# Modulation product and sum fused on VectorE, and another order of the first loads

## The chip, the cores and the metric

The kernel runs on one core of a Trainium2 chip. The metric is the device time of one execution in microseconds (us), taken as the median of several runs. Engines are called by short names: PE is TensorE (matrix products), PEld its weight loads, DVE is VectorE, ACT is ScalarE, POOL is GpSimd, and SP is SyncE, which here only issues transfers.

## The reference, cut to what matters

The program is a four-layer transformer (`first_block`) whose result goes into a two-layer one (`second_block`), whose feed-forwards and mixers are scaled and shifted by `m` and `mc`. All data are float32, the sequence is 256 tokens of width 1024, the feed-forward width is 2816.

```python
def first_block(x, ...):
    for i in range(DEPTH):                       # 4 layers
        x = x + 0.5 * swiglu(rmsnorm(x, ffn1_norm[i]), ffn1_w_gu[i], ffn1_w_down[i])
        x = x + mixer(i, x)                      # delta rule, stick breaking, sparse attention, delta rule
        x = x + 0.5 * swiglu(rmsnorm(x, ffn2_norm[i]), ffn2_w_gu[i], ffn2_w_down[i])

def second_block(x, c, ctx, c_ctx, mod_w, mod_b, ...):
    for i in range(DEPTH_2):                     # 2 layers
        m  = jnp.split((jax.nn.silu(c)     @ mod_w[i] + mod_b[i])[:, None, :], N_MOD, axis=-1)
        mc = jnp.split( jax.nn.silu(c_ctx) @ mod_w[i] + mod_b[i],              N_MOD, axis=-1)
        ...
```

The part that the change touches is `silu(c) @ mod_w` and `silu(c_ctx) @ mod_w`: two vectors of 1024 times a matrix of 1024 x 9216 for each of two layers. The kernel computes it as products and sums of rows while the first block runs, since it depends on nothing in it.

## The kernel before, in words

**Order of the work.** `op_list` (L32) gives the operations one after the other: `ffn1_0`, `mix_0`, `ffn2_0`, `ffn1_1`, `mix_1` and so on. Each engine has its own program that walks this list, and the engines meet through semaphores. The order on each engine is written out by hand, so an instruction that waits holds up all that stands behind it on its engine.

**Weights.** The weights come in 540 pieces of 128 x 2048 float32 (1024 KB). SP loads them in order into three slots of `raw`. For each piece ACT writes a rounded copy `w_hi` (`hi`), DVE writes the remainder `w_lo = raw - w_hi` (`lo`, L1698), and PE multiplies with three matrix products per block (`products`, L542 to L544): high by high, low by high, high by low. A slot of `raw` comes free when `lo` is done, a slot of `w_hi` and `w_lo` when PE is done with the piece (`w_used`). `split_to(n)` in the ACT and DVE programs stands for "do `hi` (or `lo`) for all pieces up to n".

**A feed-forward operation** has 33 pieces and 11 steps (`STEPS`). Step s multiplies the normalised input by two pieces (`gate_up`), ACT takes `silu` of the gate, DVE multiplies it with the other half (`gated`, L1772 to L1774), PE transposes the product (`turn_hid`, L639), ACT and DVE split that into high and low (`hid_hi`, and `hid_low` at L1778), and PE multiplies by the third piece (`down`). `down` of step s - 1 stands behind `gate_up` of step s in PE's order. Before a mixer the last `turn_hid` and the last `down` stand earlier among the products of the last step than before another feed-forward. At an operation's opening PE turns the tokens (`turn`, L595, with the identity matrix from `const`), ACT scales and rounds them (`turned_high`), and DVE forms the remainder (`turned_low`, L1726).

**The modulation** runs inside the seven feed-forward operations of `MOD_OPS`: `ffn1_0`, `ffn2_0`, `ffn1_1`, `ffn2_1`, `ffn1_2`, `ffn2_2`, `ffn1_3`. There are 72 pieces of 1024 KB, and 92 jobs: the first 20 pieces serve both vectors, the other 52 one. POOL loads a piece into one of two buffers (L2462), multiplies 128 x 2048 numbers by the vector in `m_rows` (L2473), and ACT sums the two halves of that product, each with one 128 x 1024 activation that also writes its sum (`modulation`, L1248 in ACT's program and L2453 in POOL's). ACT takes up to two jobs of a step ahead of `silu_gate` and a third at the step's end.

```python
nc.gpsimd.tensor_tensor(halves(m_prod[:, g % 2, :]), halves(m_raw[:, m % 2, :]),
                        m_rows[:, w, :].unsqueeze(1).to_broadcast([P, 2, D]), ALU.mult).then_inc(mod_products, 1)
...
ins = fn(v, v, ACT.Copy, accum_out=der[:, l, w, j:j + 1])
```

**The start.** SP issues the vectors `vec` (402.5 KB), the tokens `x` (1024 KB), all constants `const` (2176 KB, of which the first 64 KB are the identity), a row of weights `row` (512 KB), and then the pieces. `LOADS` is 3: PE, ACT and POOL wait for the first three of these together.

## Time and profile before

| | |
|---|---|
| three runs | 3728.39, 3732.11, 3737.72 us |
| median | 3732.11 us |
| the profiled execution | 3729.55 us, span 3727.4 us from the first to the last instruction |
| mean granted TensorE clock in it | 0.975 |

All times in the rows further down are of that one profiled execution and count from its first instruction. In a row of the timeline the first number is the start, the second the duration; where several instructions are merged (x12) it runs from the start of the first to the end of the last. The duration of a matrix product in a row holds its way through the pipeline, so that consecutive starts tell the pace. A bracket at the end of a row says how long the engine was idle before it and which instruction ended that.

### The profile page before, as it was taken

To read this page: it belongs to the slowest core of one execution; us is meant where nothing else is said; L and a number is where in the kernel's file an instruction comes from. 1 tells how busy PE (TensorE), PEld (TensorE's weight loads), DVE (VectorE), ACT (ScalarE), POOL (GpSimd) and SP (SyncE) were. 2 spreads that over 40 slices of the span, in tenths; PEclk is the share of its full clock that TensorE was granted. 3 is DMA by queue.
4 is the path that set the end of the run, shared out by engine and by line. 5 is a ranking of instruction groups with operands and counts; after the bars stand their busy time and mean duration, and the time that the engine had idled before them with its cause. 6 is when DMAs were issued, how large, how long until landed. Compare 5 with 4: busy or idle time off the path is not lost. (4 is left out here: it accounts for less than half of the span.)

```text
span 3727.4 us, 44764 instructions
## 1 busy us (share of the span) xinstructions
PE 3511.3 (94%) x18374; PEld 2976.0 (80%) x18374; DVE 2191.6 (59%) x2284; ACT 1872.3 (50%) x2398; POOL 584.6 (16%) x208
## 2 busy tenths in 40 slices
PE   7999899999899997699999999999999899999999
PEld 6888778888788876588878878888888678788887
DVE  4666566665566656656667665555455554545554
ACT  4664356654456563356554444555453444544443
POOL 1511114241033430134330100000000000000000
PEclk9999899999999998899999999999999999999999
DMA  6642146664276762276753135555454225454453
GB/s 248 226 154 74 56 181 223 217 237 159 108 268 240 271 231 102 106 267 247 265 209 126 46 127 189 181 177 192 173 181 161 77 103 190 170 182 153 162 205 128
DMA packets 89975, 653.54 MB, mean 175 GB/s; under 512 B 10032, under 2 KB 10032, under 8 KB 10928
## 3 DMA queue, kind: packets, MB, share of 16 engines
q1 hardware_dynamic: 78768, 573.10, 42.4%
q0 software_dynamic: 11008, 77.60, 5.8%
q8 instruction: 148, 2.42, 0.3%
q14 instruction: 51, 0.42, 0.0%
HBM read 649.61 MB, written 1.05 MB: 175 GB/s over the span
## 5 line engine op out<-in xcount | busy, mean ns | idle before, releaser
L1698 DVE TENSOR_TENSOR w_lo<-raw,w_hi 128x2048 fp32r<-128x2048 f32 x540 | 1391.0, 2581 | 671.0 <-ACT w_hi L1165 670.9
L1165 ACT ACTIVATE w_hi<-raw 128x2048 fp32r<-128x2048 f32 x540 | 1030.2, 1912 | 523.9 <-PE acc L544 371.3
L542 PE MATMUL wrk<-w_hi,h_hi 128*128 128x512 f32 (+1 forms) x2464 | 959.8, 390 | 34.6 <-DVE w_lo L1698 22.6
L544 PE MATMUL wrk<-w_hi,h_lo 128*128 128x512 f32 (+1 forms) x2464 | 943.8, 383 | 0.0
L543 PE MATMUL wrk<-w_lo,h_hi 128*128 128x512 f32 (+1 forms) x2464 | 942.1, 382 | 0.0
L542 PEld LDWEIGHTS wrk<-w_hi,h_hi 128*128 128x128 f32 x2464 | 464.8, 189 | 125.3 <-DVE w_lo L1698 29.0
L2473 POOL TENSOR_TENSOR arena<-arena,c 128x2048 f32<-128x2048 f32 x92 | 467.3, 5083 | 562.0 <-ACT arena L1165 531.5
L544 PEld LDWEIGHTS wrk<-w_hi,h_lo 128*128 128x128 f32 x2464 | 464.3, 188 | 92.0
L543 PEld LDWEIGHTS wrk<-w_lo,h_hi 128*128 128x128 f32 x2464 | 465.3, 189 | 84.9 <-issue 0.5
L542 PE MATMUL acc<-w_hi,hid_hi 128*128 128x512 f32 x1144 | 448.0, 392 | 2.9 <-DVE hid_lo L1778 2.8
L544 PE MATMUL acc<-w_hi,hid_lo 128*128 128x512 f32 x1144 | 445.4, 389 | 0.0
L543 PE MATMUL acc<-w_lo,hid_hi 128*128 128x512 f32 x1144 | 445.1, 389 | 0.0
L1165 ACT ACTIVATE hid_hi<-wrk 128x512 fp32r<-128x512 f32 x143 | 85.5, 598 | 466.7 <-PE wrk L639 466.7
L1165 ACT ACTIVATE arena<-wrk 128x256 f32<-128x256 f32 (+2 forms) x261 | 127.1, 488 | 305.9 <-PE wrk L544 170.7
L542 PEld LDWEIGHTS acc<-w_hi,hid_hi 128*128 128x128 f32 x1144 | 214.8, 188 | 49.1 <-issue 5.7
L544 PEld LDWEIGHTS acc<-w_hi,hid_lo 128*128 128x128 f32 x1144 | 214.7, 188 | 44.9
L543 PEld LDWEIGHTS acc<-w_lo,hid_hi 128*128 128x128 f32 x1144 | 214.9, 188 | 43.7
L1165 ACT ACTIVATE arena<-arena 128x1024 f32<-128x1024 f32 (+2 forms) x238 | 231.3, 979 | 26.8 <-DVE arena L2123 17.5
L1778 DVE TENSOR_TENSOR hid_lo<-wrk,hid_hi 128x512 fp32r<-128x512 f32 x143 | 98.4, 688 | 204.0 <-ACT hid_hi L1165 204.0
L542 PE MATMUL wrk<-h_hi,w_hi 128*128 128x256 f32 x596 | 178.1, 299 | 22.5 <-DVE h_lo L1729 12.0
L542 PE MATMUL acc<-h_hi,w_hi 128*128 128x256 f32 x576 | 170.3, 296 | 9.3 <-DVE w_lo L1698 8.9
L543 PE MATMUL wrk<-h_lo,w_hi 128*128 128x256 f32 x596 | 176.0, 295 | 0.0
(266 smaller groups left out, 3974.8 us busy)
## 6 DMA issues: line engine op xcount, KB each, us to landing
raw<-in_wts SPq DMA_DIRECT2D x540, 1024.0 KB, 4.8
arena<-in_mods POOLq DMA_DIRECT2D x72, 1024.0 KB, 5.2
const<-in_const SPq DMA_DIRECT2D x1, 2176.0 KB, 10.0
c<-in_bias POOLq DMA_DIRECT2D x8, 256.0 KB, 3.0
x<-in_x SPq DMA_DIRECT2D x1, 1024.0 KB, 5.3
c<-in_c SPq DMA_DIRECT2D x1, 1024.0 KB, 4.7
out<-x SPq DMA_DIRECT2D x1, 1024.0 KB, 3.9
row<-in_rows SPq DMA_DIRECT2D x1, 512.0 KB, 11.4
```

What stands on the lines that cost most here:

```text
L542: nc.tensor.matmul(o, l_h, r_h, start=first, stop=False, skip_group_check=True)
L543: nc.tensor.matmul(o, l_h, r_l, start=False, stop=False, skip_group_check=True)
L544: return nc.tensor.matmul(o, l_l, r_h, start=False, stop=last, skip_group_check=True)
L1165: return nc.scalar.activation(o, i, f, **kw)
L1698: tt(w_lo[:, ns % SLOTS, :], raw[:, ns % SLOTS, :], w_hi[:, ns % SLOTS, :].bitcast(F32), ALU.subtract).then_inc(lo_ready, 1)
L1778: tt(hid_lo[:, s % 2, :, :], wrk[:, use[name, f"t{s}"] % BANKS, :].rearrange("p (a b) -> p a b", b=T), hid_hi[:, s % 2, :, :].bitcast(F32) ...
L2473: nc.gpsimd.tensor_tensor(halves(m_prod[:, g % 2, :]), halves(m_raw[:, m % 2, :]), m_rows[:, w, :].unsqueeze(1).to_broadcast([P, 2, D]), A ...
```

## The change

1. A modulation job is now two DVE operations, `scalar_tensor_tensor` with `accum_out`: each multiplies 128 x 1024 numbers by the vector and writes the sum into `der`. POOL's product and ACT's sums are gone, and with them the semaphore `mod_products`. POOL still issues the loads of the pieces, each after the sum of the job that frees its buffer.
2. In a step DVE does the first job behind `hid_low` of the step before, ahead of the second `lo` of the step; the others at the end of the step.
3. SP loads the identity, the tokens, the vectors, then the first three pieces, then the rest of the constants with a semaphore of their own (`const_loaded`), and the row. Each engine waits for the rest of the constants ahead of the second operation.
4. In the first operation ACT scales three of the four groups of turned tokens ahead of the first piece, then the fourth, then the second and third piece. DVE does the same.

```diff
+            sp.dma_start(const[:, 0:P], const_d[:, 0:P]).then_inc(loaded, 16)
+            sp.dma_start(x[:], x_d[:]).then_inc(loaded, 16)
             sp.dma_start(vec[:], vec_d[:]).then_inc(loaded, 16)
-            sp.dma_start(x[:], x_d[:]).then_inc(loaded, 16)
-            sp.dma_start(const[:], const_d[:]).then_inc(loaded, 16)
-            sp.dma_start(row[:], rows_d[:, 0, :]).then_inc(row_loaded, 16)
...
-            load_all(0, ahead)
+            load_all(0, SLOTS)
+            sp.dma_start(const[:, P:NCONST], const_d[:, P:NCONST]).then_inc(const_loaded, 16)
+            sp.dma_start(row[:], rows_d[:, 0, :]).then_inc(row_loaded, 16)
+            load_all(SLOTS, ahead)
...
             def ffn(i, name, prm):          # ACT
-                split_to(ns + 1)
+                if i:
+                    split_to(ns + 1)
                 turned_high(i, 0, 0)
                 turned_high(i, 0, 1)
...
                 turned_high(i, 1, 0)
+                if i == 0:
+                    split_to(ns)
                 turned_high(i, 1, 1)
+                split_to(ns + 1)
                 split_to(ns + 2)
...
-                    for g in mine[:2]:
-                        modulation(g)
                     silu_gate(s, 0)
                     silu_gate(s, 1)
...
-                    for g in mine[2:]:
-                        modulation(g)
...
+            def modulation(g):              # DVE
+                m, w = MOD_JOBS[g]
+                l = 2 * m // (9 * KC)
+                dve.wait_ge(mod_landed[m % 2], 16 * (m // 2 + 1))
+                if g:
+                    dve.wait_ge(mod_sums, g)
+                for b in range(2):
+                    j = 2 * m + b - l * 9 * KC
+                    ins = stt(m_prod[:, b, 0:D], m_raw[:, m % 2, b * D:(b + 1) * D], 1.0, m_rows[:, w, :], ALU.mult, ALU.mult, accum_out=der[:, l, w, j:j + 1])
+                ins.then_inc(mod_sums, 1)
...
             def ffn(i, name, prm):          # DVE
...
+                if i == 0:
+                    split_to(ns)
+                    turned_low(i, 1, 1)
                 split_to(ns + 1)
...
                     split_to(ns + 3 * s + 1)
                     hid_low(s - 1)
+                    for g in mine[:1]:
+                        modulation(g)
                     split_to(ns + 3 * s + 2)
                     gated(s, 0)
                     gated(s, 1)
                     if s < STEPS - 1:
                         split_to(ns + 3 * s + 3)
+                    for g in mine[1:]:
+                        modulation(g)
...
                 for g in mod_jobs(name):    # POOL
                     m, w = MOD_JOBS[g]
-                    pool.wait_ge(mod_landed[m % 2], 16 * (m // 2 + 1))
-                    if g >= 2:
-                        pool.wait_ge(mod_sums, g - 1)
-                    halves = lambda a: a.rearrange("p (a b) -> p a b", b=D)
-                    nc.gpsimd.tensor_tensor(halves(m_prod[:, g % 2, :]), halves(m_raw[:, m % 2, :]),
-                                            m_rows[:, w, :].unsqueeze(1).to_broadcast([P, 2, D]), ALU.mult).then_inc(mod_products, 1)
                     if m + 2 < end and (g + 1 == len(MOD_JOBS) or MOD_JOBS[g + 1][0] != m):
-                        pool.wait_ge(mod_products, g + 1)
+                        pool.wait_ge(mod_sums, g + 1)
                         load(m + 2)
```

**Order of the instructions at the start, ACT.** These are the first rows of ACT's program; `h_hi` is the rounded tokens (four instructions a group), `w_hi` the rounded pieces. Before:

```order
L1162 ACT_TABLE_LOAD
L1165 ACTIVATE small<-vec 128x16
L1165 ACTIVATE w_hi<-raw 128x2048 x2
L1165 ACTIVATE h_hi<-acc,vec 128x128 x16
L1165 ACTIVATE w_hi<-raw 128x2048
```

And with the change:

```order
L1166 ACT_TABLE_LOAD
L1169 ACTIVATE small<-vec 128x16
L1169 ACTIVATE h_hi<-acc,vec 128x128 x12
L1169 ACTIVATE w_hi<-raw 128x2048
L1169 ACTIVATE h_hi<-acc,vec 128x128 x4
L1169 ACTIVATE w_hi<-raw 128x2048 x2
```

The first three groups of tokens have moved ahead of the first piece, and the second piece has moved behind the fourth group.

**Order in the last step of `ffn1_0`, DVE.** `hid_lo` is `hid_low`, the two instructions on `wrk,stat,arena` are `gated`, and `x<-acc,x` adds the operation's result to the tokens. Before:

```order
L1698 TENSOR_TENSOR w_lo<-raw,w_hi 128x2048 x2
L1778 TENSOR_TENSOR hid_lo<-wrk,hid_hi 128x512
L1698 TENSOR_TENSOR w_lo<-raw,w_hi 128x2048
L1772 SCALAR_TENSOR_TENSOR arena<-wrk,stat,arena 128x256 x2
L1778 TENSOR_TENSOR hid_lo<-wrk,hid_hi 128x512
L1698 TENSOR_TENSOR w_lo<-raw,w_hi 128x2048
L1859 SCALAR_TENSOR_TENSOR x<-acc,x 128x512 x2
```

And with the change:

```order
L1690 TENSOR_TENSOR w_lo<-raw,w_hi 128x2048
L1785 TENSOR_TENSOR hid_lo<-wrk,hid_hi 128x512
L1750 SCALAR_TENSOR_TENSOR arena,der<-arena,c 128x1024 x2
L1690 TENSOR_TENSOR w_lo<-raw,w_hi 128x2048
L1779 SCALAR_TENSOR_TENSOR arena<-wrk,stat,arena 128x256 x2
L1750 SCALAR_TENSOR_TENSOR arena,der<-arena,c 128x1024 x2
L1785 TENSOR_TENSOR hid_lo<-wrk,hid_hi 128x512
L1690 TENSOR_TENSOR w_lo<-raw,w_hi 128x2048
L1874 SCALAR_TENSOR_TENSOR x<-acc,x 128x512 x2
```

Two jobs of two operations each stand in the step now, one ahead of its second `lo`, one between `gated` and the last `hid_low`. Each of the seven operations has two jobs in its last step.

## Rows read from the trace of the kernel before

**Rows 1.** Busy time, share of the span, instructions of each engine (profile page, part 1).
```profile
PE 3511.3 (94%) x18374; PEld 2976.0 (80%) x18374; DVE 2191.6 (59%) x2284; ACT 1872.3 (50%) x2398; POOL 584.6 (16%) x208
```
**Rows 2.** Busy time by stretch: PE, PEld, DVE, ACT, POOL (instructions), clock, DMA share, GB/s.
```profile
63.91:80.68 16.77, 16.77 (x77) 13.90 (x77) 15.67 (x7) 8.45 (x7) 12.19 (x3) 1.00 0.78 311
2288.04:2304.81 16.77, 16.77 (x78) 13.90 (x77) 8.95 (x7) 8.97 (x7) 0.00 (x0) 1.00 0.54 188
```
**Rows 3.** Timeline of the start, engines PE, ACT and DVE.
```profile
11.72 2.82 PE L595 MATMUL acc<-const,x 128*128 128x128 f32 x12 [11.72 <-DMA const<-in_const]
...
16.18 1.91 ACT L1165 ACTIVATE w_hi<-raw 128x2048 fp32r<-128x2048 f32 x1 [4.26 <-DMA raw<-in_wts]
18.65 1.91 ACT L1165 ACTIVATE w_hi<-raw 128x2048 fp32r<-128x2048 f32 x1 [0.56 <-DMA raw<-in_wts]
20.47 3.18 ACT L1165 ACTIVATE h_hi<-acc,vec 128x128 fp32r<-128x128 f32 x12
...
24.73 4.48 DVE L1698 TENSOR_TENSOR w_lo<-raw,w_hi 128x2048 fp32r<-128x2048 f32 x2
27.07 0.79 PE L542 MATMUL wrk<-w_hi,h_hi 128*128 128x512 f32 x1 [12.52 <-DVE w_lo L1698]
...
28.09 0.63 PE L544 MATMUL wrk<-w_hi,h_lo 128*128 128x512 f32 x1
28.51 0.63 PE L542 MATMUL wrk<-w_hi,h_hi 128*128 128x512 f32 x1
...
32.41 1.14 ACT L1165 ACTIVATE h_hi<-acc,vec 128x128 fp32r<-128x128 f32 x4 [8.75 <-PE acc L595]
33.42 1.93 ACT L1165 ACTIVATE w_hi<-raw 128x2048 fp32r<-128x2048 f32 x1
...
34.95 0.39 PE L542 MATMUL wrk<-w_hi,h_hi 128*128 128x512 f32 x1
35.17 0.39 PE L543 MATMUL wrk<-w_lo,h_hi 128*128 128x512 f32 x1
```
**Rows 4.** Loads: transfer, queue, count, KB each, median us from issue to landing.
```profile
arena<-in_mods POOLq DMA_DIRECT2D x72, 1024.0 KB, 5.2
...
x<-in_x SPq DMA_DIRECT2D x1, 1024.0 KB, 5.3
```
**Rows 5.** PE waiting for `w_lo`: total, times, longest; stretches 500:1360, 1540:1600, 1720:1790.
```profile
PE wrk L542 <- DVE w_lo L1698: 4.8, 6, 1.2
...
PE wrk L542 <- DVE w_lo L1698: 1.7, 2, 1.2
...
PE wrk L542 <- DVE w_lo L1698: 1.9, 2, 1.4
```
**Rows 6.** Timeline, DVE and PE, openings of `ffn2_1` and (last row) `ffn2_3`.
```profile
1022.61 6.35 DVE L1698 TENSOR_TENSOR w_lo<-raw,w_hi 128x2048 fp32r<-128x2048 f32 x1 [0.62 <-ACT w_hi L1165]
1029.02 0.50 PE L542 MATMUL wrk<-w_hi,h_hi 128*128 128x512 f32 x1 [1.21 <-DVE w_lo L1698]
...
2213.07 2.29 DVE L1698 TENSOR_TENSOR w_lo<-raw,w_hi 128x2048 fp32r<-128x2048 f32 x1 [0.66 <-ACT w_hi L1165]
```
**Rows 7.** Timeline, ACT, DVE and PE, last step of `ffn1_0`.
```profile
201.09 0.60 ACT L1165 ACTIVATE hid_hi<-wrk 128x512 fp32r<-128x512 f32 x1 [3.90 <-PE wrk L639]
...
208.05 0.88 DVE L1772 SCALAR_TENSOR_TENSOR arena<-wrk,stat,arena 128x256 f32<-128x256 f32 x2 [2.23 <-ACT arena L1165]
208.98 0.66 PE L639 MATMUL wrk<-const,arena 128*128 128x128 f32 x4 [1.10 <-DVE arena L1772]
...
210.69 0.69 DVE L1778 TENSOR_TENSOR hid_lo<-wrk,hid_hi 128x512 fp32r<-128x512 f32 x1 [1.76 <-ACT hid_hi L1165]
211.53 0.47 PE L542 MATMUL acc<-w_hi,hid_hi 128*128 128x512 f32 x1 [0.50 <-DVE hid_lo L1778]
```
**Rows 8.** PE's waits over the span: total, times, longest.
```profile
PE wrk L639 <- DVE arena L1772: 4.4, 4, 1.1
```
**Rows 9.** Groups by line: shapes, count, busy us, mean ns, idle before.
```profile
L1956 DVE SCALAR_TENSOR_TENSOR arena<-arena 128x1024 f32<-128x1024 f32 x4 | 4.9, 1226 | 18.5 <-ACT arena L1165 18.5
L1165 ACT ACTIVATION_READ_ACCUMULATOR arena<-arena 128x1 f32 x184 | 34.8, 189 | 0.0
L2367 DVE RECIPROCAL small<-small 128x1 f32<-128x1 f32 (+1 forms) x24 | 3.7, 155 | 3.2 <-ACT arena L1165 3.0
```

More of the change, by code:

```diff
@@ L368, in build @@
         loaded = sem("loaded")
+        const_loaded = sem("const_loaded")
         hi_ready = sem("hi_ready")
@@ L391, in build @@
         mod_landed = [sem(f"mod_landed{q}") for q in range(2)]
-        mod_products = sem("mod_products")
         mod_sums = sem("mod_sums")
@@ L1154, in _ @@
             for i, (kind, name, prm) in enumerate(ops):
+                if i == 1:
+                    pe.wait_ge(const_loaded, 16)
                 if name not in INSIDE:
@@ L1246, in h_high @@
                     fn(h_hi[:, k, :], h[:, k, :], ACT.Copy).then_inc(h_hi_ready, 1)
-            def modulation(g):
-                m, w = MOD_JOBS[g]
-                l = 2 * m // (9 * KC)
-                act.wait_ge(mod_products, g + 1)
-                for b in range(2):
-                    v, j = m_prod[:, g % 2, b * D:(b + 1) * D], 2 * m + b - l * 9 * KC
-                    ins = fn(v, v, ACT.Copy, accum_out=der[:, l, w, j:j + 1])
-                ins.then_inc(mod_sums, 1)
             def ffn(i, name, prm):
@@ L1286, in hid_high @@
                     fn(hid_hi[:, s % 2, :, :], wrk[:, use[name, f"t{s}"] % BANKS, :].rearrange("p (a b) -> p a b", b=T), ACT.Copy).then_inc(hid_hi_ready, 1)
-                jobs = mod_jobs(name) if name in MOD_OPS else []
-                first = 2 if name in ROWS_IN else 1
-                share = lambda s: len(jobs) * max(s - first, 0) // (STEPS - 1 - first)
                 act.wait_ge(rstd_ready, 2 * before(i, "norm") + 2)
@@ L1295, in ffn @@
                 for s in range(1, STEPS):
-                    mine = jobs[share(s - 1):share(s)]
                     split_to(ns + 3 * s + 1)
@@ L1685, in _ @@
                     act.wait_ge(mod_sums, mods_before(i))
+                if i == 1:
+                    act.wait_ge(const_loaded, 16)
                 if name not in INSIDE:
@@ L1779, in hid_low @@
                        hid_hi[:, s % 2, :, :].bitcast(F32), ALU.subtract).then_inc(taken, 1)
+                jobs = mod_jobs(name) if name in MOD_OPS else []
+                first = 2 if name in ROWS_IN else 1
+                share = lambda s: len(jobs) * max(s - first, 0) // (STEPS - 1 - first)
                 gated(0, 0)
@@ L1784, in ffn @@
                 for s in range(1, STEPS):
+                    mine = jobs[share(s - 1):share(s)]
                     split_to(ns + 3 * s + 1)
                     hid_low(s - 1)
+                    for g in mine[:1]:
+                        modulation(g)
                     split_to(ns + 3 * s + 2)
@@ L2433, in _ @@
                     dve.wait_ge(mod_sums, mods_before(i))
+                if i == 1:
+                    dve.wait_ge(const_loaded, 16)
                 if name not in INSIDE:
@@ L2500, in _ @@
             for i, (kind, name, prm) in enumerate(ops):
+                if i == 1:
+                    pool.wait_ge(const_loaded, 16)
                 if kind == "gdn":
```

## The prediction

> **What bounds the kernel now.** I read the busy times first: PE works in 94% of the span, DVE in 59%, ACT in 50%, POOL in 16% [rows 1]. An average over stages says little, so I next read two steps of a feed-forward, one with modulation and one without, in the view by stretch. Both last 16.77 us and PE is busy in all of it, though POOL works 12.19 us in the first and nothing in the second [rows 2]. So inside a feed-forward PE sets the pace, modulation or not, and DVE has room: 8.95 us of 16.77 without modulation. What the change can move lies only where PE waits. I read the timeline of the start, PE's waits by what ended them, the openings of the operations and the last step of one. PE starts its products at 27.07 us, having waited 12.52 us for `w_lo` [rows 3]. In the openings of five feed-forwards with modulation it waits for `w_lo` again [rows 5]. In four last steps it waits for `gated`, 4.4 us in all, and briefly for `hid_lo` [rows 7, 8].
>
> **The start.** Before, PE turns tokens only when the whole of `const` is there, at 11.72. ACT puts the first two pieces (16.18 and 18.65) ahead of the tokens, and PE gets `w_lo` at 27.07 [rows 3]. Now step by step:
> - The tokens landed 5.3 us after they were issued, by about 6.5 us, with the vectors ahead of them [rows 4]. The same two loads with 64 KB of identity are there at about 6.7: a piece of 1024 KB takes 18.65 - 16.18 = 2.47 us, so 64 KB takes 0.15 us.
> - PE turns 12 blocks in 2.82 us, to 9.5. ACT follows after the first group (0.95 us) with its 12 instructions of 3.18 us, to 10.9.
> - The first piece lands at 6.7 + 2.5 = 9.2, so it is not late. `hi` takes 1.91, `lo` 4.48 / 2 = 2.24: PE starts at 15.1 and not 27.07.
> - From there to the fourth group's `turned_high` it was 32.41 - 27.07 = 5.34 us; then ACT needed 1.01 us until the next `hi` [rows 3]. In the new order the second piece stands behind that: 15.1 + 5.3 + 1.0 + 1.9 + 2.3 + 0.1 = 25.7 us until PE can use it. It used it at 34.95 before [rows 3]. The start therefore wins 9.2 us and not 12: a wait of about 2.5 us takes the place of part of the old one. The third piece follows directly, `hi` by 25.2 and `lo` by 28, needed at 31.1.
> - The rest of the constants and the row now stand ahead of the fourth piece in SP's queue: 2112 + 512 KB, about 6.3 us behind the third piece, at about 20.5; the fourth piece needs its slot from `lo` of the first (15.1) and lands by 23, and ACT, which has the statistics to do first, takes it near 31. No cost. If that cover went, PE would wait what the landing lacks.
>
> The lower bound of this term is 3.9 us: if the transfers shared the bandwidth instead of going in order, the first piece would be there no earlier than now (16.18), and the second `w_lo` at 31. The upper bound is 11.9, no second wait.
>
> **The openings.** A product on POOL stretches a `lo` that it overlaps: in the opening of `ffn2_1` the third piece's `lo` takes 6.35 us and PE waits 1.21 us for it and some 0.46 us for the next; in `ffn2_3`, at the same place and without modulation, it takes 2.29 and PE does not wait [rows 6]. With POOL's product gone and the DVE jobs starting no earlier than step 2, nothing stands there. Five openings (`ffn1_1`, `ffn2_1`, `ffn1_2`, then `ffn2_2`, `ffn1_3`) lose 4.8 + 1.7 + 1.9 = **8.4 us** [rows 5]. The bound below is 7.4, a fifth of a microsecond left at each.
>
> **The job on DVE.** No row shows this operation with a sum. The nearest is L1956, the same operation without a sum, two float32 sources in SBUF, 128 x 1024: 1226 ns [rows 9], and its successor can start some 50 ns earlier, as the 2.24 a piece against 2.29 shows [rows 3, 6]. Reading the sum costs ACT 189 ns, mostly overlapped, and a DVE operation on one column 155 ns [rows 9]. I take d = 2.5 us a job, between 2.3 (sum free) and 2.9 (sum never overlapped, at ACT's 189). DVE gains 92 x 2.5 = 230 us of work. In a step with two jobs that is 8.95 + 5.0 = 14.0 of 16.77 us: room. In the order within a step, a job behind `hid_low` ends 4 us ahead of when PE needs the `lo` behind it, and the second job ends about when the next `hi` does. The 92 products of POOL and 184 sums on ACT that go away cost PE nothing inside a step, and their removal gives nothing there.
>
> The new wait of DVE for a piece of the modulation has `lo` queued behind it. POOL reloads a buffer after the sum; issue to landing is 5.2 us [rows 4], and the same buffer is used again two jobs later, 16 us on average. Hidden; it would take landings three times as slow.
>
> **The last steps.** In `ffn1_0`, ACT's two jobs (4.2 us) stood ahead of `silu_gate`, so `gated` ended at 208.93, PE turned at 208.98 instead of 207.88, and took `hid_lo` at 211.53 [rows 7]. Now `hid_low` begins at 201.75 (`hid_hi` ends 201.69), job 1 at 202.4, `lo` behind it to 204.6 + d, `gated` to 205.5 + d, job 2 to 205.5 + 2d, the last `hid_low` and PE's start at 206.3 + 2d = **211.3**. The first wait shrinks (PE turns at 208.1), the second grows, and 0.2 us is left, four times [rows 8]: 0.9 us. At d = 2.3 it is 2.5 us won, at d = 2.9 2.3 us lost, and the sign turns at d = 2.6. Ahead of another feed-forward (three times) PE has 2.7 us more of `down` before it needs `hid_lo`, at 212.2 on this clock: no wait up to d = 2.95.
>
> **Sum.** 9.2 + 8.4 + 0.9 = 18.5 us off the profiled execution's 3729.55: 3711.0. The median of the runs stands 2.6 us higher; on its scale, **3713 us**. A measurement of this kernel can tell about 0.3% (11 us) from no change.
>
> **A rule that speaks against it.** L1956 reads two float32 sources in SBUF and takes 1226 ns for 1024 elements, the pace of `lo` with 2.29 us for 2048 [rows 6, 9]. The Trainium skill, Vector Engine (DVE) Microarchitecture Reference, section 7 (Points that are easy to get wrong), says that this operation with two SBUF sources that are not bf16 runs at half throughput, since both read ports are taken and none is left for reading the accumulator back. The row contradicts it for the form without a sum; no run here shows the form with one. By the row the sum is 3713, by the rule rival A's 3740.
>
> **Rivals.**
> - **A: the sum halves the pace of the job.** Then each operation costs what 2048 elements cost, 2.29 us [rows 6], d = 4.6. Steps still fit on the whole: 92 jobs stand in 61 steps, 1.5 a step, 8.95 + 6.9 = 15.9 of 16.77 us, two-job steps running over and recovering. The last steps don't: PE gets `hid_lo` at 206.3 + 9.2 = 215.5, 4.0 us later than before, four times, and 3.3 later than 212.2, three times: 25.9 lost against 17.6 won. That is 8 us slower than before, 3740. It decides from d = 4.0 on, 2 us an operation. For: sources and destination are all float32 in SBUF. Against: L1956, alike in all but the sum. 10%.
> - **B: the transfers of the start don't go in order**, or PE's pace falls again after the new wait (0.42 us a product at 28.09 to 28.51, 0.22 at 34.95 [rows 3]; nine products cost 1.8 us). At the bound of 3.9 us the sum is 13.2: 3719. For: PE began slowly after its 12.52 us of idling. Against: `x` landed in 5.3 us though `const` was issued right behind it. 9%.
> - **C: the openings keep their waits**, because `hi` or a landing is late next once `lo` is not. 8.4 less: 3722. For: ACT's `hi` ended each `lo`'s wait there by 0.62 us. Against: the last of [rows 6]. 5%.
>
> **How the numbers follow.** My forecast has 76%. It spans 3705 (d = 2.3, less second wait, a run at the low end of the three) to 3719 (d = 2.9, pace falling). The range reaches through B and C to 3724 and leaves out A and the tails. Faster by over 0.3% means below 3720.9: the forecast and B less their tails, 0.83. C and A, and those tails, lie within 0.3%: 0.14. Slower by over 0.3% (above 3743.3) takes d near 5: 0.03.
>
> **What would show it.** In the changed profile: PE's first 128 x 512 product near 15 us, a wait near 23 to 26 for the second `w_lo`; every `lo` of a feed-forward near 2.29 us; no PE wait for `w_lo` in the five openings; job operations of 1.2 to 1.3 us; in four last steps a PE wait of 1.3 us for `hid_lo` and one of 0.2 to 0.3 for `gated`; steps of 16.77 us. Job operations of 2 us or more, or steps above 16.8 us, would make the prediction wrong.

## The result, and the profile after

The changed kernel takes **3709.06 us** (median of 3698.44, 3709.01, 3709.11 and 3713.16), beside 3730.25 us for the kernel before in runs on the same chip; the ratio over all runs is 0.9931 [0.9915, 0.9947], that of the two medians 0.9943. In later runs on another occasion it was 3709.69 us beside 3733.74, 0.9945 [0.9933, 0.9957]. The forecast was 3713 us, with a range from 3705 to 3724. The median lies 4 us below the forecast; the execution that was profiled, 3698.44 us, lies 6.6 us below the range, and why it does is a question of its own, answered below.

| | before | after |
|---|---|---|
| the profiled execution, us | 3729.55 | 3698.44 |
| its span, us | 3727.4 | 3696.0 |
| mean granted TensorE clock | 0.975 | 0.979 |

Busy time, share of the span and instructions of each engine in the kernel after (profile page, part 1), the line that answers to [rows 1]:

```profile
PE 3494.8 (95%) x18374; PEld 2964.1 (80%) x18374; DVE 2235.1 (60%) x2652; ACT 1691.0 (46%) x2030; POOL 114.8 (3%) x116
```

POOL lost 470 us of work and ACT 181; PE has as many instructions as before. DVE took on the whole modulation and yet gained a mere 44 us. The groups by line of the kernel after (shapes, count, busy us, mean ns, idle before) say why:

```profile
L1690 DVE TENSOR_TENSOR w_lo<-raw,w_hi 128x2048 fp32r<-128x2048 f32 x540 | 1234.1, 2290 | 640.6 <-ACT w_hi L1169 640.5
...
L1750 DVE SCALAR_TENSOR_TENSOR arena<-arena,c 128x1024 f32<-128x1024 f32 x184 | 217.4, 1219 | 0.0
```

and a further row of the same groups:

```profile
L1750 DVE DVE_READ_ACCUMULATOR arena<-arena,c 128x1 f32 x184 | 15.3, 83 | 0.0
```

The 540 `lo` fell from a mean of 2581 ns (1391.0 us, the same group in the kernel before) to 2290 ns, 157 us less: DVE got most of the modulation's 217 us back because its `lo` no longer lie under POOL's products (how, the experiment on the openings shows). An operation with a sum takes 1219 ns, no more than L1956 without one [rows 9], and reading the sum takes DVE 83 ns.

**Start.** The timeline of the start of the kernel after (as [rows 3], with PE, ACT and DVE):

```profile
8.21 2.82 PE L597 MATMUL acc<-const,x 128*128 128x128 f32 x12 [8.21 <-DMA vec<-in_vec]
9.36 3.20 ACT L1169 ACTIVATE h_hi<-acc,vec 128x128 fp32r<-128x128 f32 x12 [0.96 <-PE acc L597]
...
12.37 1.99 ACT L1169 ACTIVATE w_hi<-raw 128x2048 fp32r<-128x2048 f32 x1
14.39 2.29 DVE L1690 TENSOR_TENSOR w_lo<-raw,w_hi 128x2048 fp32r<-128x2048 f32 x1 [0.67 <-ACT w_hi L1169]
...
16.74 0.80 PE L544 MATMUL wrk<-w_hi,h_hi 128*128 128x512 f32 x1 [5.71 <-DVE w_lo L1690]
...
21.84 1.14 ACT L1169 ACTIVATE h_hi<-acc,vec 128x128 fp32r<-128x128 f32 x4 [7.48 <-PE acc L597]
...
22.86 3.72 ACT L1169 ACTIVATE w_hi<-raw 128x2048 fp32r<-128x2048 f32 x2
...
27.16 0.79 PE L544 MATMUL wrk<-w_hi,h_hi 128*128 128x512 f32 x1 [2.62 <-DVE w_lo L1690]
...
28.18 0.63 PE L546 MATMUL wrk<-w_hi,h_lo 128*128 128x512 f32 x1
...
28.61 0.63 PE L544 MATMUL wrk<-w_hi,h_hi 128*128 128x512 f32 x1
```

The order of events is the one foretold, each late by a little: tokens are turned at 8.21, products start at 16.74, and PE stops again for the second `w_lo`, until 27.16. One event was not in the sum: behind that stop PE's products start 0.43 us apart (28.18 to 28.61) and not 0.23.

**Openings and last steps.** PE's waits over the span of the kernel after (total, times, longest):

```profile
PE wrk L544 <- DVE w_lo L1690: 13.9, 8, 5.7
...
PE acc L544 <- DVE hid_lo L1785: 4.5, 6, 0.9
```

Before, the same two waits were 24.3 us in 17 and 2.8 us in 6, and the one for `gated` [rows 8] 4.4 us; this last is gone from the list. In the stretches of [rows 5] no wait for `w_lo` is left. The last step of `ffn1_0` (timeline, DVE, the place of [rows 7]):

```profile
196.23 1.22 DVE L1750 SCALAR_TENSOR_TENSOR arena<-arena,c 128x1024 f32<-128x1024 f32 x1
197.37 0.08 DVE L1750 DVE_READ_ACCUMULATOR arena<-arena,c 128x1 f32 x1
197.37 1.22 DVE L1750 SCALAR_TENSOR_TENSOR arena<-arena,c 128x1024 f32<-128x1024 f32 x1
...
198.51 2.29 DVE L1690 TENSOR_TENSOR w_lo<-raw,w_hi 128x2048 fp32r<-128x2048 f32 x1
200.72 0.87 DVE L1779 SCALAR_TENSOR_TENSOR arena<-wrk,stat,arena 128x256 f32<-128x256 f32 x2
...
203.79 0.69 DVE L1785 TENSOR_TENSOR hid_lo<-wrk,hid_hi 128x512 fp32r<-128x512 f32 x1
```

One job takes 198.51 - 196.23 = **2.28 us** from its start to that of the next instruction: the accumulator is read while the next operation already runs (both at 197.37). PE's timeline of the same step:

```profile
201.65 0.66 PE L641 MATMUL wrk<-const,arena 128*128 128x128 f32 x4
...
204.62 0.47 PE L544 MATMUL acc<-w_hi,hid_hi 128*128 128x512 f32 x1 [0.93 <-DVE hid_lo L1785]
```

PE turns `gated` without waiting, and waits 0.93 us for `hid_lo`. Before it waited 1.10 and 0.50.

**Where the time went, operation by operation.** The time of an operation below runs from the start of the previous one's last update of `x` (for `ffn1_0` the start of the span) to the start of its own, read from the timelines. "Feed-forwards and rest" are all operations but the four mixers, `attn` and `conv`; behind the start of the last update some 5.6 us remain to the end of the span.

| us | before | before again | after | after again |
|---|---|---|---|---|
| `ffn1_0` | 219.99 | 220.39 | 213.09 | 213.30 |
| `ffn1_1` | 189.79 | 189.80 | 186.84 | 186.83 |
| `ffn2_1` | 188.74 | 188.68 | 186.48 | 186.50 |
| `ffn1_2` | 189.87 | 189.91 | 186.86 | 186.83 |
| `ffn2_2` | 188.75 | 188.66 | 186.50 | 186.48 |
| `ffn1_3` | 190.06 | 189.97 | 186.83 | 186.83 |
| `ffn2_3` (no modulation) | 186.52 | 186.49 | 186.46 | 186.54 |
| feed-forwards and rest | 2507.9 | 2509.4 | 2486.8 | 2487.1 |
| mixers, `attn`, `conv` | 1213.9 | 1216.6 | 1203.7 | 1215.1 |

The change makes the feed-forwards and the rest 21.1 us shorter, where 18.5 were predicted. Of these, 20.7 are in the seven operations with modulation. Another 0.6 are in `b0_ffn1`, which the change does not touch: it took 194.16 and 195.47 us in the two profiles of the kernel before and 193.58 with the change. The remaining 10 us of the first profiled execution come from operations that it does not touch.

### The profile page after: what moved, and what is told of

It reads as the page before. It is cut to its first block and busy times, and to the rows that moved or that the text cites. A ratio compares the mean times of both kernels' runs of the same rounds, so it can differ in the third digit from the quotient of the medians.

```text
span 3696.0 us, 44676 instructions
## 1 busy us (share of the span) xinstructions
PE 3494.8 (95%) x18374; PEld 2964.1 (80%) x18374; DVE 2235.1 (60%) x2652; ACT 1691.0 (46%) x2030; POOL 114.8 (3%) x116
## 3 DMA queue, kind: packets, MB, share of 16 engines
q8 instruction: 148, 2.42, 0.3%
## 5 line engine op out<-in xcount | busy, mean ns | idle before, releaser
L1690 DVE TENSOR_TENSOR w_lo<-raw,w_hi 128x2048 fp32r<-128x2048 f32 x540 | 1234.1, 2290 | 640.6 <-ACT w_hi L1169 640.5
L544 PE MATMUL wrk<-w_hi,h_hi 128*128 128x512 f32 (+1 forms) x2464 | 958.1, 389 | 24.3 <-DVE w_lo L1690 12.2
L1750 DVE SCALAR_TENSOR_TENSOR arena<-arena,c 128x1024 f32<-128x1024 f32 x184 | 217.4, 1219 | 0.0
L1169 ACT ACTIVATE arena<-wrk,stat 128x256 f32<-128x256 f32 x176 | 84.0, 477 | 212.9 <-PE wrk L546 212.8
## 6 DMA issues: line engine op xcount, KB each, us to landing
const<-in_const SPq DMA_DIRECT2D x1, 2112.0 KB, 16.8
```

The source lines that it names most:

```text
L544: nc.tensor.matmul(o, l_h, r_h, start=first, stop=False, skip_group_check=True)
L1169: return nc.scalar.activation(o, i, f, **kw)
L1690: tt(w_lo[:, ns % SLOTS, :], raw[:, ns % SLOTS, :], w_hi[:, ns % SLOTS, :].bitcast(F32), ALU.subtract).then_inc(lo_ready, 1)
L1750: ins = stt(m_prod[:, b, 0:D], m_raw[:, m % 2, b * D:(b + 1) * D], 1.0, m_rows[:, w, :], ALU.mult, ALU.mult, accum_out=der[:, l, w, j:j + 1])
```

## The experiments

### The clock in the mixers: change or chance?

Both kernels were profiled once more, unchanged.

> The changed kernel, unchanged, in other executions. Theory: outside the mixers and attention and convolution its profile repeats the first one within 1 us (2486.8 us), that is 21 us less than the kernel before; what more or less the whole shows comes from half-clock stretches, so these blocks differ from the first profile (1203.7 us) by 2 to 12 us, and the ratio lies between 0.992 and 0.996. Rival (the change also speeds the mixers): they stay near 1204 us, and the ratio is 0.992 or less.

> The kernel before, unchanged, in another execution. Theory (half-clock stretches in the mixers fall differently in each execution): the feed-forwards agree with the first profile within 0.2 us each, while mix_0, mix_3 and the attention differ from it by 2 to 8 us, and the difference is half of the difference in time at half clock. Rival (the change itself moved the mixers): the mixers agree as well, within 0.5 us each.

Measured: 3709.69 us (3707.62 to 3720.66) for the changed kernel, one run of 3734.0 for the kernel before. `mix_0` in three executions, as busy time of PE, PEld, DVE, ACT and POOL (instructions), clock, DMA share and GB/s; first the kernel before:

```profile
220.00:492.00 272.00, 247.41 (x1758) 227.81 (x1756) 168.89 (x271) 121.85 (x177) 29.79 (x12) 0.94 0.23 82
```

the changed kernel, first profile:

```profile
213.10:478.80 265.70, 240.29 (x1758) 221.53 (x1756) 168.91 (x271) 121.84 (x178) 29.81 (x12) 0.96 0.24 84
```

and the changed kernel again:

```profile
213.30:486.00 272.70, 248.42 (x1758) 228.69 (x1756) 168.81 (x270) 121.79 (x177) 29.82 (x12) 0.93 0.23 82
```

DVE, ACT and POOL do the same work to 0.1 us in all three. Only PE's clock differs, 0.96 against 0.94 and 0.93, and PE's busy time with it. The same kernel thus gave 265.7 and 272.7 us; and the kernel before, run again, gave 270.1 in `mix_3` where it had given 264.0. What sets the granted clock of an execution there is open. That the 10 us were the luck of the first profiled execution, the second profile shows: its mixers, `attn` and `conv` take 1215.1 us, as before. An effect of a few us it does not exclude; the last part of this section comes back to that. Of what was expected of the kernel before, only a part came: `mix_0` repeated to 0.2 us, `attn` differed by 1.7, and `b0_ffn1` by 1.3 where 0.2 was the bound. In 17 runs of the kernel before the spread was 3725.2 to 3740.8 us.

### Each half alone

The start alone: the changed kernel with the modulation of the kernel before put back (POOL's products, ACT's sums).

```diff
+                    for g in mine[:2]:          # ACT
+                        modulation(g)
...
-                    for g in mine[:1]:          # DVE
-                        modulation(g)
```

> Only the new order of loads and of the first operation; modulation stays on POOL and ACT. Theory (from the two traces): PE gets the second w_lo 7.8 us earlier (27.2 against 34.95), pays about 1.7 us for products that run at half pace after the new wait, so 6 us are won: 3724 against 3730. In its profile the first operation ends 6 us earlier, the openings of the five feed-forwards keep their two waits for w_lo, the last steps keep 1.1 and 0.5 us. Rival (the sum of the prediction): 9.2 us, 3721. Rival (clock): what PE wins or loses in the mixers follows from when they start, so the time may move by up to 10 us either way with no change in any feed-forward.

The modulation alone: the kernel before with the two DVE operations a job, and the old order of loads.

```diff
+                    for g in mine[:1]:          # DVE, behind hid_low
+                        modulation(g)
...
-                    nc.gpsimd.tensor_tensor(halves(m_prod[:, g % 2, :]), halves(m_raw[:, m % 2, :]),
-                                            m_rows[:, w, :].unsqueeze(1).to_broadcast([P, 2, D]), ALU.mult).then_inc(mod_products, 1)
...
-                        pool.wait_ge(mod_products, g + 1)
+                        pool.wait_ge(mod_sums, g + 1)
```

> Only the jobs on DVE; loads and first operation as before. Theory: five openings win 11.2 us (2.2 each: 1.65 of waits by the rows and 0.3 for each of the two waits that the idle column leaves out), four last steps 0.8 each, 3.2: together 14.4, 3716 against 3730. In its profile feed-forwards with modulation last as long as ffn2_3 (186.5 us from the last update of x to the next) and PE's first product stays at 27 us. Rival (the sum of the prediction): 8.4 + 0.9 = 9.3, 3721. Rival (POOL's absence also helps the mixers): 20 us or more.

Measured: 3717.9 us (0.9957 [0.9945, 0.9969]) and 3717.45 us (0.9951 [0.9932, 0.997]). By operations the start takes the feed-forwards and the rest to 2500.7 us, 7.2 less, and the modulation to 2493.9, 14.0 less. Together that is 21.2, what the whole change gave: the two halves add up and don't meet. The start alone moves `ffn1_0` (213.06, 6.9 less); of the other feed-forwards only `b0_ffn1` differs by more than 0.3, by the 0.6 that come and go without an edit. Six us had been expected of the start alone and 14.4 of the modulation alone. The medians show more than the operations: 16.5 and 17.0 us against that of the kernel before on the same occasion, 3734.42.

### The openings without the fusion

The forecast said that PE's waits in the openings come from a POOL product that lies over a `lo`. Then it should be enough to start the products later, with POOL and ACT doing the job as before:

```diff
                 load(start)
                 load(start + 1)
+                pool.wait_ge(taken, use[name, "t0"] + 1)
                 for g in mod_jobs(name):
```

> The kernel before, with POOL's first product held until the first hid_low of the operation is done; products, sums and loads stay where they were. Theory (a product on POOL stretches the lo that it overlaps, and in the opening alone PE needs that lo): the waits for w_lo in the five openings go, 2.2 us each, 11 us: 3719 against 3730; lo is still 3 us on average later in the operation, where it costs nothing, and the last steps keep 1.1 and 0.5 us. Rival (the lo of the opening is late because of hi or a landing): the waits stay, 3730.

Measured: 3719.0 us (3713.59 to 3720.92), 0.9954 [0.9942, 0.9966]. The five openings became shorter by 2.14 (`ffn1_1`), 2.19, 2.24, 2.28 and 2.42 us, **11.3 us** in all. In its opening of `ffn2_1` the `lo` ahead of POOL's first product are free and those under the products are not (timeline, DVE, of this kernel):

```profile
1024.66 4.49 DVE L1698 TENSOR_TENSOR w_lo<-raw,w_hi 128x2048 fp32r<-128x2048 f32 x2 [1.32 <-ACT w_hi L1165]
...
1030.66 5.93 DVE L1698 TENSOR_TENSOR w_lo<-raw,w_hi 128x2048 fp32r<-128x2048 f32 x1 [0.91 <-ACT w_hi L1165]
```

and POOL's timeline there:

```profile
1029.84 4.60 POOL L2474 TENSOR_TENSOR arena<-arena,c 128x2048 f32<-128x2048 f32 x1 [17.26 <-DVE hid_lo L1778]
```

The product at 1029.84 lies over the `lo` at 1030.66, which takes 5.93 us in place of 2.29; PE does not wait for that one, since a step has room. The rows show what a stretch is: the product ends at 1034.44, and the `lo` at 1036.59, 2.15 us later. So it is in the whole trace of the kernel before: 68 `lo` began while one of these products ran and took over 2.4 us, and each of them ended 2.15 to 2.16 us after the product's end. The 55 that began ahead of a product took at most 2.30, like those that no work of POOL touched. Such a `lo` is not slowed, then; it does its work once the product has ended, and what it loses is about what is left of the product when it begins. What holds it is not shown. So the cause holds, and the fusion is not what heals the openings: no product there is. All `lo` together still take 1390.7 us in this kernel, as before. A stretched `lo` inside a step cost nothing; 11 of the 14 us of the fusion are the openings.

But five openings were to give 8.4 us. The rows of PE around one of these waits in the kernel before (timeline, the row of 1029.02 is in [rows 6]) show why they gave more:

```profile
1027.19 0.39 PE L543 MATMUL wrk<-w_lo,h_hi 128*128 128x512 f32 x1
1027.42 0.39 PE L544 MATMUL wrk<-w_hi,h_lo 128*128 128x512 f32 x1
...
1029.35 0.40 PE L543 MATMUL wrk<-w_lo,h_hi 128*128 128x512 f32 x1
```

Products start 0.23 us apart, and each has a duration of 0.39. The idle time of 1.21 at 1029.02 counts from the end of the one at 1027.42, 0.39 after its start, whereas its successor would have started 0.23 after. And the first product behind the wait takes 0.33 to the next. So this wait cost 1029.35 - 1027.42 - 2 x 0.23 = 1.47 us, not 1.21. With about ten waits in the five openings that is 2.6 of the missing 2.9 us.

### Twice the work on DVE

Each job computes its two products and sums twice, the first time into places that nothing reads:

```diff
                 for b in range(2):
                     j = 2 * m + b - l * 9 * KC
+                    stt(m_prod[:, b, D:2 * D], m_raw[:, m % 2, b * D:(b + 1) * D], 1.0, m_rows[:, w, :], ALU.mult, ALU.mult, accum_out=area(12288, 2)[:, b:b + 1])
                     ins = stt(...)
```

> The changed kernel with each product and sum done twice on DVE, the first into scratch, so that a job takes 4.56 us instead of 2.28. This prices the job as rival A of the prediction did. Theory: steps still last 16.77 us, PE gets the last hid_lo 2 x 2.28 = 4.56 us later in four last steps before a mixer (18.2 us) and 3.1 us late in three before a feed-forward (9.3): 27.5 us more than the changed kernel, 3736 against 3709 of it, 6 us above the kernel before. Rival (DVE becomes the bound inside the steps): steps of 17.5 us and more, 50 us more than the changed kernel. Rival (DVE's work is hidden): no change, 3709.

Measured: 3742.81 us (3740.81 to 3747.35), 1.0023 [1.0014, 1.0032]: slower than the kernel before, by 8 us. This is rival A by force, since d is now 4.6. The feed-forwards and the rest take 2523.4 us, 36.6 more than with the change and 15.5 more than in the kernel before; the median shows only 8.4 of these 15.5. All seven modulation operations pay, the four ahead of a mixer by 4.4 to 6.6 us and the three ahead of another feed-forward by 3.2 to 4.8. PE's waits in the stretch of 660 to 1010 us, which holds two last steps (total, times, longest):

```profile
PE acc L544 <- DVE hid_lo L1786: 5.1, 2, 3.2
PE wrk L641 <- DVE arena L1780: 3.3, 2, 2.5
```

The forecast had priced the first of these two waits for this case. The second, for `gated`, was left out: with d of 4.6 the first job pushes `lo` and `gated` behind it too late, and PE waits 2.2 to 2.9 us for it in each of the four last steps before a mixer. A third loss was left out too, PE's pace behind the wait (timeline of this kernel, the last step of `ffn1_1`):

```profile
868.46 0.47 PE L544 MATMUL acc<-w_hi,hid_hi 128*128 128x512 f32 x1 [3.22 <-DVE hid_lo L1786]
...
869.72 0.63 PE L545 MATMUL acc<-w_lo,hid_hi 128*128 128x512 f32 x1
870.15 0.63 PE L546 MATMUL acc<-w_hi,hid_lo 128*128 128x512 f32 x1
```

From 869.30 to 872.28 the products start 0.43 us apart and not 0.23. That happens behind five of the seven waits for `hid_lo`, and in `ffn1_0` behind that for `gated`. In `ffn2_2` it does not, although `ffn2_0`, `ffn2_1` and `ffn2_2` wait the same 1.84 us: the first two pay 4.8 us each, `ffn2_2` 3.2, where 3.1 were expected. The difference, 1.6 us, is the price of the slow pace. Hence 36.6 us in place of the 27.5 expected.

### A second piece that comes sooner

The wait at 27.16 us is there because ACT takes the second piece only behind the fourth group of tokens. This variant of the changed kernel takes it ahead of that group, on ACT and on DVE:

```diff
                 turned_high(i, 1, 0)            # ACT
-                if i == 0:
-                    split_to(ns)
-                turned_high(i, 1, 1)
                 split_to(ns + 1)
+                turned_high(i, 1, 1)
...
-                if i == 0:                      # DVE
-                    split_to(ns)
-                    turned_low(i, 1, 1)
                 split_to(ns + 1)
```

> The changed kernel, but in the first operation the second piece is split ahead of the fourth group of tokens on ACT and DVE. Theory: PE's wait of 2.6 us for the second w_lo goes, and with it the 3.4 us at half pace behind it (1.7 us), 4.3 us in all: its first operation ends near 208.5 to 209 us instead of 213. Rival: the second piece has not landed by then, and PE still waits 1 us or more. The time over all follows it by about 4 us (3705 on the scale where the changed kernel has 3709), beside what the clock does in the mixers (some 10 us from run to run).

Measured: 3702.8 us (3692.84 to 3710.82), 0.9916 [0.99, 0.9933] of the kernel before. `ffn1_0` takes 207.65 us, 5.4 less than with the change. PE's waits in its first 215 us:

```profile
PE acc L597 <- DMA vec<-in_vec: 7.4, 1, 7.4
PE wrk L544 <- DVE w_lo L1688: 5.7, 1, 5.7
```

Only the first wait for `w_lo` is left. Of the 5.4 us, 2.6 are the second stop, some 1.7 the slow pace behind it, and 0.8 go with loads that were there at 7.41 instead of 8.21 in this execution. Expected were 4.3. With 220.0 - 207.65 = 12.3 us won in `ffn1_0`, 0.3 to 0.8 of it in the last step, the start is at the upper bound that the forecast gave for "no second wait", 11.9.

### A last step without jobs

```diff
-                share = lambda s: len(jobs) * max(s - first, 0) // (STEPS - 1 - first)
+                share = lambda s: len(jobs) * max(min(s, STEPS - 2) - first, 0) // (STEPS - 2 - first)
```

The jobs of an operation now end in its last step but one.

> The changed kernel with the same jobs spread over the steps up to the last but one, so that the last step has none. Theory: in the four last steps before a mixer PE's wait for hid_lo (0.9 us, and 0.3 that the idle column leaves out) falls to at most 0.3, 1 us each, 4 us in all; feed-forwards before a feed-forward stay at 186.5 and 190.1. Rival: hid_hi or the transposes are late next, and nothing is won. Rival: three or more jobs crowd other steps and a step becomes longer than 16.77 us.

Measured: 3707.66 us (3699.48 to 3708.91), 0.9934 [0.992, 0.9947]. Each last step ahead of a mixer but that of `ffn1_0` (0.2) won 0.5 us (`ffn1_1` 186.29 for 186.84) and not the whole wait of 0.9; 1.7 us in all, where 4 were expected. This kernel's last step of `ffn1_0` (timeline, ACT, DVE and PE) shows what is late next:

```profile
201.18 1.91 ACT L1169 ACTIVATE w_hi<-raw 128x2048 fp32r<-128x2048 f32 x1
...
202.98 0.59 ACT L1169 ACTIVATE hid_hi<-wrk 128x512 fp32r<-128x512 f32 x1
...
203.60 0.69 DVE L1785 TENSOR_TENSOR hid_lo<-wrk,hid_hi 128x512 fp32r<-128x512 f32 x1 [1.80 <-ACT hid_hi L1169]
...
204.44 0.47 PE L544 MATMUL acc<-w_hi,hid_hi 128*128 128x512 f32 x1 [0.48 <-DVE hid_lo L1785]
```

DVE stands ready for 1.80 us. Now `hid_hi` is late, because a `hi` of 1.91 us stands ahead of it on ACT: about half of the wait was DVE's jobs, and with them gone ACT holds the other half.

### Both together, and the vectors ahead of the tokens

The two last edits in one kernel, and the same with SP issuing the vectors first, then the identity and the tokens:

> Both of the two edits above on the changed kernel. Theory: they touch different places and add up, 8 us less than the changed kernel outside the mixers (2479 us against 2487 there), 3701 on the scale where it has 3709, 0.993 times 0.998 = 0.991 of the kernel before. Rival: the sum is given back in the mixers, since what runs at half clock there depends on when they start; then 0.993.

```diff
+            sp.dma_start(vec[:], vec_d[:]).then_inc(loaded, 16)
             sp.dma_start(const[:, 0:P], const_d[:, 0:P]).then_inc(loaded, 16)
             sp.dma_start(x[:], x_d[:]).then_inc(loaded, 16)
-            sp.dma_start(vec[:], vec_d[:]).then_inc(loaded, 16)
```

> The two edits together as before, and the vectors issued ahead of the identity and the tokens. Theory (what lands last is what was issued last, and the bytes count): the three loads are there at the same 7.2 to 7.4 us, and the time is that of the two edits, 0.992 of the kernel before. Rival (the vectors' short rows land slowly behind the tokens): the three are there at 6.7 us and 0.5 us or more is won at the start, which only the profile can show.

Measured: 3703.23 us (3702.13 to 3710.56), 0.9925 [0.9911, 0.9938]; and 3703.81 us (3701.53 to 3709.57), 0.9926 [0.9914, 0.9938]. The feed-forwards and the rest take 2481.1 and 2480.9 us, 5.7 and 5.9 less than with the change, where 8 were expected. `ffn1_0` takes 208.37 and 208.22 us, 4.7 and 4.9 less than with the change, and the three other last steps ahead of a mixer give the same 0.5 us each as alone. With the vectors first, PE still begins only with the last of the three loads, now the tokens (timeline):

```profile
7.63 2.82 PE L597 MATMUL acc<-const,x 128*128 128x128 f32 x12 [7.63 <-DMA x<-in_x]
```

In the seven profiles with the vectors last this moment lies between 7.18 and 7.45 us six times, and at 8.21 in the first profile of the change. Nothing was won by the order of the three: the vectors first again, as before the change, did not bring back the 6.5 us at which the tokens had landed then (in the trace of [rows 4]). These kernels and the one with the second piece alone are the fastest of the study, 5 to 6 us below the change, on other occasions; the times don't tell the three apart.

### Do times and operations agree?

If the mixers, `attn` and `conv` owe nothing to any edit, each kernel's median time less its feed-forwards and rest must give one number, but for the spread of the medians. That of the kernel before was 3730.25 us on the occasion of the first result, 3734.42 on that of the four kernels from the start alone to the jobs done twice, 3731.04 on that of the second piece, the free last step and both, and 3733.74 on that of the repeat and the vectors first. The table has the first for the kernel before.

| kernel | median, us | feed-forwards and rest | difference |
|---|---|---|---|
| before | 3730.25 | 2507.9 | 1222.4 |
| after | 3709.06 | 2486.8 | 1222.3 |
| after again | 3709.69 | 2487.1 | 1222.6 |
| start alone | 3717.9 | 2500.7 | 1217.2 |
| fusion alone | 3717.45 | 2493.9 | 1223.5 |
| late products | 3719.0 | 2496.6 | 1222.4 |
| jobs twice | 3742.81 | 2523.4 | 1219.4 |
| second piece | 3702.8 | 2483.0 | 1219.8 |
| free last step | 3707.66 | 2485.1 | 1222.6 |
| both | 3703.23 | 2481.1 | 1222.1 |
| vectors first | 3703.81 | 2480.9 | 1222.9 |

Eight of eleven lie within 1.5 us, and all within 6.4. But the first occasion has the lowest median of the kernel before; the other three give 1223.1, 1225.8 and 1226.5 in place of 1222.4 (with the 2509.4 of its second profile all four are 1.5 less). Against the kernel before on its own occasion, each of the ten other rows has won more than its operations show: 0.1 us in the first result, 3.2 in its repeat, 9.3 with the start alone, 7.1 with the jobs done twice, 4.1 with the late products, and 0.6 to 3.4 in the others. The jobs done twice ran eleven times within 6.6 us, so that spread alone hardly explains its 7. The medians thus bear out the sizes that the operations show to some us and no better. Whether the edits also move the mixers by a few us, through when these start, is open.

## Why the prediction came out as it did

The mechanism was right, and the median came out near the forecast, in part by luck: three of its terms were mis-sized and partly cancel. What failed is the last step of the sum, from the terms to a time and a range: "18.5 us off the profiled execution's 3729.55" and "a run at the low end of the three". It put the change of the mixers, `attn` and `conv` from one execution to the next at nothing. The two profiles of the changed kernel differ there by 11.4 us, and so the profiled execution lies below the range.

- **What bounds the kernel.** Right. PE's steps hide DVE's work as long as a job is short: DVE did 217 us of products, and `ffn2_0`, which is not among the five openings nor the four last steps, stayed at 190.1 us. No job waited for its piece: their group shows 0.0 us idle before them. A step of `ffn1_0` with the change (busy times by stretch) still takes 16.77 us, all of it PE's:

```profile
76.00:92.77 16.77, 16.77 (x78) 13.89 (x77) 10.55 (x10) 7.07 (x6) 0.00 (x0) 1.00 0.51 191
```

- **The start: 9.2 us predicted, 6.9 measured** (the start alone, and 6.9 for all of `ffn1_0` with the change, where 0.3 to 0.8 belong to the last step). The path was right step by step, the second stop included (2.5 us predicted, 2.62 measured). Two steps were mis-sized. The three loads were put at 6.7 us, from the 6.5 at which `x` had landed with the vectors ahead of it [rows 4] and 0.15 for the bytes of the identity. They were complete at 7.2 to 8.2. The new order is not the reason, since with the vectors ahead of the tokens again it was 7.6; with the identity as a third load all were there 0.5 to 1.5 us later than its bytes account for. Why is open. And the slow pace behind the second stop was put into rival B, at 1.8 us with 9%. It came: about eight products 0.43 us apart, some 1.7 us. The term should have held it, for the only long stop that the rows showed was followed by just that pace. With the start alone the two make up the difference: loads 0.7 us late and 1.7 us of slow pace are the 2.3 that are missing.
- **The openings: 8.4 predicted, 11.3 measured.** The cause was right and stands on an experiment that changes nothing else. The size was taken from a column of idle time, which counts from the end of a product's duration; the time lost counts from when the next product would have started, 0.16 us earlier, and the first product behind a wait is slower besides.
- **The job on DVE: d = 2.5 predicted, 2.28 measured**, just below the lower end of 2.3. The sum is free: 1219 ns with it, 1226 without, 83 ns of reading that lies beside the next operation. The forecast let a successor start 50 ns earlier, from 2.24 us a piece against 2.29. But the 4.48 us of two pieces hold one such overlap, not two: 2 x 2.29 - 4.48 = 0.10 us. Two operations of 1.226 that each let the next start 0.10 earlier give 2.25, close to the 2.28 measured.
- **The last steps: 0.9 predicted, 2.7 measured** (the fusion's 14.0 less the openings' 11.3). At d = 2.3 the forecast had 2.5. Here the working was right, the number put into it was off. The wait for `gated`, of which 0.2 was to be left, is gone, that for `hid_lo` is 0.93 and not 1.3.
- **The sum: 18.5 predicted, 21.1 measured** (20.7 in the operations that the change touches), with errors of +2.3 (start), -2.9 (openings) and -1.8 (last steps) that partly cancel; that the median, 3709.06, agrees with the forecast to 0.11% is luck to that extent. The single execution of 3698.44 does not agree. The forecast took the one profiled execution as equal to all others but for 2.6 us, and the 9.3 us between its three runs for the whole of the spread. In the two kernels that were profiled again, the mixers, `attn` and `conv` moved by 11.4 and 2.7 us with no edit, and the 17 runs of the kernel before spread over 15.6.
- **Rival A** fell on the measured 1219 ns. The Trainium skill, Vector Engine (DVE) Microarchitecture Reference, section 7, gives half throughput to this operation with two SBUF sources that are not bf16; this trace disagrees, for the form with a sum (1219 ns) as for the one without (1226 ns), with two float32 sources. The price put on that case had the right sign, and that its total came out (8 us slower than before, predicted and measured by the medians) is luck. By operations the kernel with the jobs done twice is 15.5 us slower than the kernel before: the last steps lose 33.9 (36.6 less the 2.7 that the change wins there), where rival A lost 25.9, and the start and the openings win 18.4, where it won 17.6. The 7 us between 15.5 and 8 lie in the mixers, `attn` and `conv`, of which the forecast said nothing.
- **Rival B** came in part. The transfers did go in order: the first piece was there before ACT wanted it at 12.37, and the rest of the constants, issued at 3.86 and landed 16.8 us later, at 20.7 (20.5 foretold), held nothing up. The pace behind the stop is the part that came.
- **Rival C** fell: no wait for `w_lo` is left in the five openings.

## What to carry to other kernels

Where one engine's work is hidden and still costs time, look for the few places without cover, the openings and the last steps; there it counts when a neighbour's work begins, and an instruction's place in the queue counts, and a later start of the disturbing work may do as well as its removal. Read what a wait costs from the starts of the instructions around it, not from the idle column alone, and look at the pace behind it too. And before a difference is put down to an edit, take the same kernel's profile twice and compare operation by operation: what moves in operations that the edit doesn't touch is not the edit's.

## What the runs showed that had not been expected

- Behind a stop of 2.62 us PE ran at about half its pace again, as at its very start. In the changed kernel the rows by stretch show that spell (busy times as above, then the clock):

```profile
16.70:19.90 3.20, 3.16 (x8) 2.48 (x9) 0.00 (x0) 0.00 (x0) 0.00 (x0) 1.00 0.95 393
19.90:24.16 4.26, 4.26 (x22) 3.54 (x20) 1.13 (x4) 2.32 (x5) 0.00 (x0) 1.00 0.74 292
27.16:31.00 3.84, 3.84 (x10) 3.07 (x11) 2.15 (x1) 3.59 (x9) 0.00 (x0) 0.57 0.67 256
```

  From 27.16 to 31.00 PE does 10 instructions in 3.84 us at a granted clock of 0.57, that is, mostly at 1.2 GHz; from 19.90 to 24.16 it did 22 in 4.26 at 2.4 GHz. The first stretch is as slow, 8 in 3.20, though its row shows a clock of 1.00: at the very start of the program the clock record and the pace disagree, and the pace is what counts.
- How long such a spell lasts differs between executions of one kernel. At the first products of the changed kernel it reached from 16.74 to 19.90 us in the first profile and from 15.72 to 20.58 in the repeat. There the loads were complete 1.03 us earlier (7.18), and nothing was won: `ffn1_0` took 213.30 us against 213.09.
- Stretches of half clock inside the mixers come and go between executions of one kernel, and are worth 6 to 7 us in a single mixer.
- DVE reads an accumulator beside its next operation: operations with a sum start 1.14 us apart (196.23, 197.37, 198.51), less than the 1.22 that each lasts.
